# Expert tokens by indirect DMA instead of a one-hot matmul, down weights in pairs of rows, and eight modulation chunks at another place

## The edit

Ahead of the expert stage the tokens' rows are stored to an internal DRAM tensor, `h_rows`. For each item, one-hot times token numbers (two columns) gives the list of token numbers, and an indirect DMA on the GpSimd queue fetches those rows of 4 KB into `xtok`. The high and low copies of all tokens (`hth`, `htl`) and the copies of the gathered rows out of PSUM go. The down weights are loaded 256 rows at a time, two rows per partition (8 KB together, one load split in 6 KB and 2 KB at the ring's end, the last 128 rows alone), and the transposes of the activation take every second column to match. In layer 1, eight modulation chunks move from the projection to the attention units; what makes, stores and loads their rows follows them.

```diff
-        ada_extra = [0] + [1] * (NC - 2) + [0]
-        ADA_RET = 2 * DK - sum(ada_extra)
+        ada_extra = [[0] + [1] * (NC - 2) + [0], [0, 1, 0, 0, 1, 0, 0, 1, 0, 0, 1, 0, 0, 0]]
+        ADA_RET = NT + 1
...
-                        if l == 0 and u in ADA_AT:
+                        if u in ADA_AT:
                             ada_chunk()
...
-                def gather(r):
+                def number(r):
 
                     pe.wait_ge(pick_made, r + 1)
-                    for hf in range(2):
-                        for t in range(NT):
-                            for z, h in enumerate((moe["hth"], moe["htl"])):
-                                last = mm(psum[6 + hf][:], moe["pick"][:, t, :], h[:, t, 512 * hf:512 * (hf + 1)],
-                                          start=(t == 0 and z == 0), stop=(t == NT - 1 and z == 1))
-                        last.then_inc(gath_psum, 1)
+                    for t in range(NT):
+                        last = mm(psum[6][:, 0:2], moe["pick"][:, t, :], moe["token"][:, t, :], start=(t == 0), stop=(t == NT - 1))
+                    last.then_inc(ids_psum, 1)
...
+                def list_ids(r):
+
+                    dve.wait_ge(ids_psum, r + 1)
+                    v.tensor_copy(moe["ids"][:], psum[6][:, 0:2]).then_inc(ids_made, 1)
...
+                def fetch_rows(r):
+                    pool.wait_ge(ids_made, r + 1)
+                    pool.wait_ge(fetch_begun, r + 1)
+                    g.tensor_tensor(pstat[:, 126:127], half[:, 2:3], half[:, 2:3], ALU.mult).then_inc(fetch_begun, 1)
+                    g.indirect_dma_start(moe["xtok"][:], None, h_rows,
+                                         bass.IndirectOffsetOnAxis(ap=moe["ids"][:, 0:1], axis=0)).then_inc(xtok_full, 16)
...
+                def down_load(e, r, i):
+                    j, c0, size = ROW_LOADS[i]
+                    lo, hi = 2 * P * j, min(2 * P * (j + 1), EFF)
+                    w = w_exp_down[0, e, lo:hi, :].rearrange("(p i) n -> p (i n)", p=P)
+                    sp.wait_ge(unit_lo, EU * r + last_before(EGU + ROW_UNITS[i][-1], 2 * ERING) + 1)
+                    sp.dma_start(expert_raw(EGU + ROW_UNITS[i][0], size), w[:, c0:c0 + size]).then_inc(unit_full[ROW_SEM[i]], 16)
...
-                            last = tr(psum[b][:, P * i:P * (i + 1)], eact[:, b % 2, P * i:P * (i + 1)], ident)
+                            c0 = P * (i - i % 2)
+                            single = 4 * b + i == EF - 1
+                            cs = slice(c0, c0 + P) if single else slice(c0 + i % 2, c0 + 2 * P, 2)
+                            last = tr(psum[b][:, P * i:P * (i + 1)], eact[:, b % 2, cs], ident)
...
-                        if n == 3:
-                            dve.wait_ge(hth_made, t + 1)
-                            v.tensor_tensor(moe["htl"][:, t, :], m["htok"][:, t, :], moe["hth"][:, t, :].bitcast(f32),
-                                            ALU.subtract)
```

More of the change, by code:

```diff
@@ L69 @@
 MAX_EXTRA = (2 * TOK - 1) // P
-ROW_SEM = ((0, 0), (0, 1), (0, 2), (1, 0), (0, 3), (1, 1), (0, 4), (0, 5), (1, 2), (0, 6), (0, 7), (1, 3))
+ROW_LOADS = ((0, 0, 2 * D), (1, 0, 2 * D), (2, 0, 3 * D // 2), (2, 3 * D // 2, D // 2), (3, 0, 2 * D), (4, 0, 2 * D), (5, 0, D))
+ROW_UNITS = ((0, 1), (2, 3), (4, 5), (6,), (7, 8), (9, 10), (11,))
+ROW_SEM = (0, 1, 2, 4, 5, 6, 7)
 LAST_Q = EXPERTS - 1
@@ L93, in hybrid_step @@
     mod_rows = nc.dram_tensor("mod_rows", (DEPTH * ADA_UNITS, P, 512), f32, kind="Internal").ap()
+    h_rows = nc.dram_tensor("h_rows", (TOK, D), f32, kind="Internal").ap()
     item_rows = nc.dram_tensor("item_rows", (EXPERTS * (1 + CHUNKS_OVER) * P + 1, D), f32, kind="Internal").ap()
@@ L124, in hybrid_step @@
         gate_done, up_done, down_done = sem("gate_done"), sem("up_done"), sem("down_done")
-        ada_extra = [0] + [1] * (NC - 2) + [0]
-        ADA_RET = 2 * DK - sum(ada_extra)
-        assert ADA_RET == NT + 1
+        ada_extra = [[0] + [1] * (NC - 2) + [0], [0, 1, 0, 0, 1, 0, 0, 1, 0, 0, 1, 0, 0, 0]]
+        ADA_RET = NT + 1
+        assert [sum(q) for q in ada_extra] == [2 * DK - ADA_RET, DK - ADA_RET]
         IN, UKV, OUT = {}, {}, {}
@@ L143, in hybrid_step @@
                                 (proj_psum, NB * NT * l + NT * (p + 1)) if hf else (part_used, (NB + 2) * l + p + 1))
-                for _ in range(ada_extra[c_]):
+                for _ in range(ada_extra[l][c_]):
                     add_ada(l, 1 + a // DK, a % DK)
@@ L148, in hybrid_step @@
             for k in range(DK - ADA_RET, DK):
[L149 to L152, removed]
+                add_ada(l, 2 - l, k)
+            for k in range(DK):
+                add_ada(1, 2 * l, k)
             for j, (b, k0, nk) in enumerate(OUT_PARTS[l]):
@@ L172, in hybrid_step @@
         c_loaded, ident_loaded, const_loaded = sem("c_loaded"), sem("ident_loaded"), sem("const_loaded")
-        c_silu, cT_psum, cT_made, sigmoid_made = sem("c_silu"), sem("cT_psum"), sem("cT_made"), sem("sigmoid_made")
+        c_silu, cT_psum, cT_made = sem("c_silu"), sem("cT_psum"), sem("cT_made")
         spread_psum, shift_made = sem("spread_psum"), sem("shift_made")
@@ L201, in hybrid_step @@
         pe_phase, act_phase, dve_phase, pool_phase = (sem(n) for n in ("pe_phase", "act_phase", "dve_phase", "pool_phase"))
-        hth_made = sem("hth_made")
+        ids_made, xtok_full, fetch_begun = sem("ids_made"), sem("xtok_full"), sem("fetch_begun")
         wr_loaded, wr_hi, wr_made, lgT_psum, lgT_made, lg_psum, lg_exp, route_made, rank_psum, extra_listed = (sem(n) for n in (
             "wr_loaded", "wr_hi", "wr_made", "lgT_psum", "lgT_made", "lg_psum", "lg_exp", "route_made", "rank_psum", "extra_listed"))
-        pick_made, xtok_made, xT_psum, gath_psum, xe_hi, xe_made = (sem(n) for n in (
-            "pick_made", "xtok_made", "xT_psum", "gath_psum", "xe_hi", "xe_made"))
+        pick_made, xT_psum, ids_psum, xe_hi, xe_made = (sem(n) for n in (
+            "pick_made", "xT_psum", "ids_psum", "xe_hi", "xe_made"))
         unit_hi, unit_lo, unit_used = sem("unit_hi"), sem("unit_lo"), sem("unit_used")
         unit_full = [sem(f"unit_full{i}") for i in range(8)]
-        row_full = [sem(f"row_full{i}") for i in range(4)]
         gate_block, up_block_done, down_half = sem("gate_block"), sem("up_block_done"), sem("down_half")
@@ L312, in hybrid_step @@
             with ExitStack() as ph:
-                moe["hth"] = sb("hth", [P, NT, D], f32r, ph)
-                moe["htl"] = sb("htl", [P, NT, D], f32r, ph)
+                moe["htok"] = sb("ehtok", [P, NT, D], f32, ph)
+                moe["pair1"] = sb("pair1", [P, NT, D], f32, ph)
+                moe["token"] = sb("token", [P, NT, 2], f32r, ph)
+                moe["ids"] = sb("ids", [P, 2], u32, ph)
                 moe["cmb"] = sb("cmb", [P, NT, 8], f32, ph)
@@ L323, in hybrid_step @@
                 with ExitStack() as a:
-                    moe["htok"] = sb("ehtok", [P, NT, D], f32, a)
                     moe["hTh"] = sb("ehTh", [P, DK, TOK], f32r, a)
@@ L347, in hybrid_step @@
             pair = (sbflat[:, 3072:4096], nw[:])
-            rows_of = [moe[k][:].bitcast(f32) for k in ("hth", "htl")]
+            rows_of = [moe["htok"], moe["pair1"]]
             def bc(ap, shape):
@@ L368, in dense_free, with expert_raw @@
                 return down_done, it + 1
-            def expert_raw(n):
+            def expert_raw(n, size=None):
                 q = UNITS[n]
+                size = size or q["size"]
                 lo = q["at"] % (2 * ERING)
                 if lo < ERING:
-                    return raw[:].rearrange("p s z -> p (s z)")[:, lo:lo + q["size"]]
-                return moe["rawx"][:, lo - ERING:lo - ERING + q["size"]]
+                    return raw[:].rearrange("p s z -> p (s z)")[:, lo:lo + size]
+                return moe["rawx"][:, lo - ERING:lo - ERING + size]
             def expert_split(w, n):
@@ L385, in expert_full @@
                 if n < EGU:
-                    return unit_full[n % 8], 48 * r + 16 * (n // 8 + 1)
-                kind, i = ROW_SEM[n - EGU]
-                return (unit_full[i], 48 * r + 48) if kind == 0 else (row_full[i], 16 * r + 16)
+                    return unit_full[n % 8], (48 if n % 8 in ROW_SEM else 32) * r + 16 * (n // 8 + 1)
+                i = [n - EGU in u for u in ROW_UNITS].index(True)
+                return unit_full[ROW_SEM[i]], 48 * r + 48
             def expert_hi(act, s, r, n):
@@ L419, in hybrid_step @@
             LAST_UNITS = (0, 2, 4, 1, 3, 5)
[L421 to L424, removed]
             def act_turn(act, s, r):
@@ L459, in body @@
                             expert_hi(act, s, r + 1, n - EU)
-                        if more and n == 11:
-                            act_gather(act, s, r + 1)
                         if more and n == EGU + 5:
@@ L511, in dve_moe @@
                     expert_lo(dve, v, 0, n)
+                for t in range(NT):
```

(88 more changed lines are left out.)

## What the kernel has to compute

```python
def adaln(cvec, w_ada, b_ada):
    mod = jax.nn.silu(cvec) @ w_ada + b_ada
    return [m[:, None, :] for m in jnp.split(mod, 6, axis=-1)]

def swiglu(x, wg, wu, wd):
    return (jax.nn.silu(x @ wg) * (x @ wu)) @ wd

def moe_ffn(h, w_router, wg, wu, wd):          # wg, wu: 1024 x 1408, wd: 1408 x 1024 per expert
    ...
    for e in range(N_EXPERTS):
        out = out + combine[:, e:e + 1] * swiglu(x, wg[e], wu[e], wd[e])
```

## Where the time went without the edit

| what | value |
|---|---|
| time, median of 3 runs | 1378.35 us (1377.44 to 1379.38) |
| the profiled execution: its own time, its span | 1378.47 us, 1376.8 us |
| TensorE (PE) busy | 1283.2 us, 93% of the span |
| VectorE (DVE) busy | 844.3 us, 61% |
| ScalarE (ACT) busy | 649.0 us, 47% |
| GpSimd (POOL) busy | 210.4 us, 15% |
| hardware DMA queue of the weights | 280.73 MB, 56.0% of the 16 engines' span |
| expert stage, 1000 to 1140 us: PE, DVE, ACT busy | 139.87, 119.47, 106.00 us of 140 |
| the same stretch: DMA share and rate | 0.92, 346 GB/s |

### Its profile

How to read it: one execution, slowest core, us unless ns; L and a number is a source line. 1 busy time by engine, 2 the same in 40 slices (tenths; PEclk the granted TensorE clock), 3 DMA queues, 4 the chain that set the end, 5 groups by cost and what they waited for, 6 DMA issues and landing times.

```text
span 1376.8 us, 18410 instructions
## 1 busy us (share of the span) xinstructions
PE 1283.2 (93%) x6706; PEld 1065.4 (77%) x6707; DVE 844.3 (61%) x934; ACT 649.0 (47%) x818; POOL 210.4 (15%) x288
## 2 busy tenths in 40 slices
PE   5899988989999999989998898899999999999994
PEld 3677665778999999977666787688888888887872
DVE  0633556583342433462365675688988988987988
ACT  1433333432332332324233543477877877876771
POOL 1212931121000000021094212000000000000044
PEclk9999999999999999999999999999999999999998
DMA  9666654749443352327556133489899889899991
GB/s 345 204 234 244 223 189 169 216 150 370 165 154 121 100 174 91 109 88 264 185 200 229 39 112 112 159 313 377 332 339 380 328 338 379 329 339 331 330 387 46
DMA packets 99947, 316.44 MB, mean 230 GB/s; under 512 B 7552, under 2 KB 36448, under 8 KB 93744
## 3 DMA queue, kind: packets, MB, share of 16 engines
q1 hardware_dynamic: 89808, 280.73, 56.0%
q0 software_dynamic: 10080, 34.92, 7.9%
HBM read 298.28 MB, written 17.34 MB: 229 GB/s over the span
## 4 chain that ended last, share of the span: by engine, by line
PE 76%; DVE 12%; DMA 4%; issue 4%; ACT 2%; POOL 0%; PEld 0%; PEldq 0%; SPq 0%; DVEq 0%; ACTq 0%
PE bank L1703 15%; PE bank L1705 14%; PE bank L1704 14%; PE bank L696 6%; PE bank L679 4%; PE bank L681 4%; PE bank L680 4%; DVE wlo L402 3%; PE bank L1721 3%; DMA raw<-in_w_in 3%; DMA raw<-in_w_ada 2%; PE bank L750 2%; DVE wlo L1369 2%; PE bank L1877 2%; PE bank L1888 1%
## 5 line engine op out<-in xcount | busy, mean ns | idle before, releaser
L402 DVE TENSOR_TENSOR wlo<-raw,whi 128x1408 fp32r<-128x1408 f32 (+1 forms) x126 | 175.3, 1429 | 38.0 <-ACT whi L397 37.7
L402 DVE TENSOR_TENSOR wlo<-rawx,whi 128x1408 fp32r<-128x1408 f32 (+2 forms) x126 | 181.7, 1480 | 20.0 <-ACT whi L397 20.0
L397 ACT ACTIVATE whi<-raw 128x1408 fp32r<-128x1408 f32 (+1 forms) x126 | 149.6, 1212 | 66.0 <-PE bank L1705 65.7
L1369 DVE TENSOR_TENSOR wlo<-raw,whi 128x2048 fp32r<-128x2048 f32 (+3 forms) x42 | 87.2, 2080 | 141.1 <-ACT whi L1149 141.0
L1703 PE MATMUL bank<-whi,xeh 128*128 128x512 f32 (+1 forms) x432 | 163.9, 379 | 3.0 <-DVE wlo L402 2.6
L1705 PE MATMUL bank<-whi,xel 128*128 128x512 f32 (+1 forms) x432 | 162.6, 376 | 0.0
L1704 PE MATMUL bank<-wlo,xeh 128*128 128x512 f32 (+1 forms) x432 | 161.1, 373 | 0.0
L397 ACT ACTIVATE whi<-rawx 128x1408 fp32r<-128x1408 f32 (+2 forms) x126 | 146.8, 1211 | 25.0 <-PE bank L1705 25.0
L1149 ACT ACTIVATE whi<-raw 128x2048 fp32r<-128x2048 f32 (+3 forms) x42 | 72.3, 1721 | 171.5 <-DMA raw<-in_w_in 135.7
L1703 PE MATMUL bank<-whi,hTh 128*128 128x512 f32 (+2 forms) x336 | 127.3, 379 | 9.3 <-DVE wlo L1369 6.9
L1705 PE MATMUL bank<-whi,hTl 128*128 128x512 f32 (+2 forms) x336 | 124.2, 370 | 0.0
(11 more groups left out here) (316 smaller groups left out, 2445.4 us busy)
## 6 DMA issues: line engine op xcount, KB each, us to landing
raw<-in_w_ada SPq DMA_DIRECT2D x48, 1024.0 KB, 7.0
raw<-in_w_exp_gate SPq DMA_DIRECT2D x36, 704.0 KB, 6.4
raw<-in_w_exp_up SPq DMA_DIRECT2D x36, 704.0 KB, 6.6
rawx<-in_w_exp_gate SPq DMA_DIRECT2D x36, 704.0 KB, 6.5
rawx<-in_w_exp_up SPq DMA_DIRECT2D x36, 704.0 KB, 7.4
raw<-in_w_exp_down SPq DMA_DIRECT2D x45, 512.0 KB, 5.8
rawx<-in_w_exp_down SPq DMA_DIRECT2D x45, 512.0 KB, 6.0
raw<-in_w_in SPq DMA_DIRECT2D x16, 1024.0 KB, 5.1
```

The source lines that it names most:

```text
L397: s.activation(expert_split(wflat[0], n), expert_raw(n), ACT.Copy).then_inc(unit_hi, 1)
L402: v.tensor_tensor(expert_split(wflat[1], n), expert_raw(n), expert_split(wflat[0], n).bitcast(f32), ALU.subtract).then_inc(unit_lo, 1)
L1369: v.tensor_tensor(wlo[:, q["m"] % RING, 0:z], raw[:, q["n"] % RING, 0:z], whi[:, q["m"] % RING, 0:z].bitcast(f32), ALU.subtract).then_inc( ...
```

## On the chip

New time over old: 0.990, so faster.

The kernel after takes 1364.36 us (median of 12 runs, 1360.51 to 1370.66), the kernel before 1378.05 us in the same sitting (12 runs). The ratio is 0.990, 95% interval 0.9881 to 0.9919: 13.7 us or 1.0% are won. The two profiled executions have spans of 1376.8 and 1361.3 us, 15.5 us apart.

What follows compares the result with a forecast made beforehand. TensorE was taken to set the pace in the expert stage. 20.5 + 3.4 + 2.5 - 4 = 22.4 us saved gave 1356 us, with 8 times in 10 between 1347 and 1369; chance of faster by over 0.2% was 0.88.

Steps and rivals of the forecast that it cites:

- 12 matmuls per item: Expert loop: each gather's 2.76 us on TensorE shrinks to about 0.2 us, so eight gathers save 20.5 us.
- The first fetch: Ahead of the experts: a serial fetch through the software queue takes 7 us in place of 3, losing 4 us.
- The three subtractions ahead of the experts: Ahead of the experts: three subtractions like the one of 1.13 us leave the chain, saving 3.4 us.
- The moved modulation chunks: Layer 1: moving eight saves 4.5 us of projection waits, less about 2 us of attention disturbance: 2.5 us won.
- The weight stream: Expert items: nearest limit, asked for 377 GB/s; staying at 348 GB/s, items lose 1.5 us each, kernel near 1389 us.
- pairs of rows: Down-weight loads: 8 KB packets instead of 4 KB move the stream from 334 nearer 416 GB/s, so it just fits.
- a share of 0.94: Expert items where down rows dominate: DMA share at 334 GB/s, cited for the weight stream as nearest limit.

## Afterwards

### Why the prediction was right, and where its steps missed

The kernel became 13.7 us faster, 1378.05 to 1364.36 us; 22.4 us were forecast, and 1364 us lies inside the range. The direction came from the right cause. Of the four terms of the sum one was near, one near by luck and two were far off, and a remark beside it was wrong.

**The main cause: 12 matmuls per item left the stream of the engine that sets the pace.** TensorE is busy through a whole item before and after, and an item went from 51.17 to 49.10 us. With the gather alone put back the items are 51.3 us apart again, and the stretch from the first expert matmul to the end takes 490.1 us, against 490.6 us before and 472.5 us after. So 18.1 us came between the two profiles, of which the gather put back shows 17.7 us. The forecast was 20.5 us, 2.56 us for each of eight gathers; in the six steady items 2.07 us came each. Where the rest went can be read in part: an item with the three small matmuls takes 49.11 us and the last one, without them, 48.75 us, so they cost 0.36 us and not 0.2; strided transposes cost 0.08 us (49.02 us without them). Some 0.2 us remain, in which the same expert matmuls run a little longer; that is not explained. That the total is not lower owes something to luck: the stretch with the further item became 3.8 us shorter, 55.5 to 51.75 us, and with the gather put back it was already 54.35 us. In the kernel before TensorE waited 2.6 us there and then ran at the lower level of its clock for about 3 us (granted clock 0.72 on average from 1246 to 1252 us); in the kernel after, and with the gather put back, it kept its full clock there behind waits of 2.4 and 2.8 us.

**The first fetch: forecast a loss of 4 us, measured 8.1 us.** Nothing overlaps with it, so its latency counts in full: from the copied router logits to the first expert matmul 24.6 us in place of 16.5 us. It was sized at 7 us and took 9.31 us on the chain, because the weight loads run beside it on the same DMA engines. With those loads held back until it had landed it took 4.46 us. The other 1.8 us of the miss are steps that the sum left out. From the small matmuls to the start of the fetch 1.55 us pass, for the list and GpSimd's start. From the landed rows to the first expert matmul 3.86 us pass, where it was 2.82 us behind the gather; the eight transposes there take 1.94 us, and four take 0.44 us inside an item. The way ahead of the small matmuls was 0.8 us shorter. That fetches later in the loop take 8.5 to 10.1 us costs nothing, since an item has time for them.

**The three subtractions ahead of the experts: forecast 3.4 us, measured 0.9 to 1.2 us.** They did leave the chain, but the load of the router weights took their place: it was issued behind the last residual update and landed 7.22 us after its issue, with TensorE waiting 1.8 us. From the last update to the first router matmul it takes 14.6 us with the subtractions (the kernel before, and the one with the gather put back) and 13.4 to 13.7 us in four kernels without them. With the router weights loaded early it took 12.1 us. The step read the chain's present owner and not the runner-up, which was close in the kernel before (the load's issue, VectorE's use of the weights, and the load's time to landing):

```profile
L1089 POOL DMA_DIRECT2D wr<-in_w_router x1: 908/908/908, 854.7 to 854.7; - x1
...
L509 DVE TENSOR_TENSOR wrl<-wr,wrh x1: 214/214/214, 863.4 to 863.4; 128x64 fp32r<-128x64 f32 x1
...
DMA to landing us min/median/max: 5.8/5.8/5.8
```

It landed at about 860.5 us, only 2.9 us ahead of that use, and it was issued behind the same update. From the last update to the copied logits the two profiles differ by more, 20.6 and 17.8 us, but 1.6 us of that is TensorE's clock: the 24 router matmuls took 5.9 us before, partly at the lower level, and 4.4 us after. In three other kernels with the same code there they took 5.9 us too, so these 1.6 us are no gain of the change.

**The moved modulation chunks: forecast 2.5 us, measured 3.4 us by the medians with and without the move, not separated from zero by the traces.** The net was near by luck, as the parts were not. The forecast set 4.5 us of saved waits against 2 us of disturbance. Between the two profiles, the way from the projection's first matmul to the attention's first exponential became 18.1 us shorter. The moved chunks themselves are 8.5 us of that; the other 9.6 us are TensorE standing 5.9 us less and its other work running 3.7 us shorter. The way from there to the first copy of the mixed heads became 9.1 us longer, the 8.5 us of the chunks and 0.6 us more, and the output projection 5.7 us longer. Most of the last is a new chain: modulation rows made after the attention units, stored, loaded back (11.33 us), and only then the split of the next weights. TensorE stands 3.6 us for it; with the chunks put back that wait is gone. So the disturbance came behind the attention units and not in them.

**The weight stream was named as the nearest limit, and pairs of rows as what lets it fit. It fits without them.** With single rows of 4 KB the stream moves the same 374 GB/s and the items are 49.02 us apart. The forecast expected pairs to move the 334 GB/s where down rows dominate nearer 416; at the same place of an item they moved 341 GB/s and single rows 338. VectorE is busy for all 10 us of that stretch in each of the three kernels, and a load waits for low parts that VectorE makes; that this sets the rate there is argued and not shown. Nor was a share of 0.94 a ceiling: over the items it was 0.92 before and 0.97 with single rows, whose items TensorE filled without a wait. On packets the Trainium skill's page "DMA: Bandwidth & Descriptors" (section "Specifications") puts line rate at transfers of 512 B and more; packets of 4 and 8 KB at an equal 374 GB/s agree with it.

Sum between the two profiles: 18.1 for the loop, -8.1 for the first fetch, 2.8 around the router (1.2 of the subtractions, 1.6 of the clock), 3.4 for the chunks and -0.7 ahead of layer 1 are 15.5 us.

### What to carry to other kernels

Work taken out of the stream of the engine that sets the pace paid most of its length here, per pass (2.07 us of 2.76 us); what replaces it is free only where it can run ahead, so look at its first use, where it stands on the chain with its whole latency and beside whatever starts there. When a step on the chain is removed, read when the next releaser came and not only how long the step took: the gain ends there. A high DMA share under a consumer that is itself full does not yet show a limit: here 0.92 rose to 0.97 and TensorE did not wait. When the rates of two kernels are compared in a window, put it at the same place of their loops.

### What the runs showed of the hardware

The same indirect fetch of 128 rows of 4 KB landed in 4.46 us with the DMA engines to itself (they moved 118 GB/s) and in 9.31 us beside weight loads (they moved 400 GB/s). Packets of 8 KB in place of 4 KB lowered the engines' share from 0.97 to 0.95 at an equal 374 GB/s. And a wait of TensorE cost more than its length: during the first fetch its granted clock fell, 0.66 on average from 870 to 890 us where the kernel with the gather put back had 0.92, and after the wait for the modulation rows its matmuls ran 0.43 us each for about 5 us, at the lower of the two levels, where they take 0.24 us at full clock.
